# Output banks and side banks that take turns in the latent and memory steps of an attention layer

## The edit

A function gives the output bank of a step: 6 (with 7) for the odd pairs and heads of the latent and memory steps, otherwise 4 (with 5). Side work gets a fourth slot, bank 4, and in the latent and memory steps uses the two banks that the current pair or head does not. A side group must be complete when a pair or head closes; in the step that closes a latent pair no new group is begun. The first value matmuls of a pair or head wait for the side evictions of their own banks, and a side group that takes a former output bank waits for the copy of that bank. The copies on VectorE and the logarithm on ScalarE read the bank that the function names.

```diff
-    pj = Ring(nc, c["sems"], "pj", 3)
-    SIDE = (6, 7, 5)
+    pj = Ring(nc, c["sems"], "pj", 4)
+    SIDE = (6, 7, 5, 4)
...
+    def out_bank(i):
+
+        return 6 if U[i][0] != "sb" and U[i][2] % 2 else 4
...
-        third = True
-        used = [0, 0, 0]
+        banks = (0, 1, 2)
+        used = [0] * len(SIDE)
+        copied = {}
...
-            slot = min(range(3 if third else 2), key=lambda s: used[s])
+            slot = min(banks, key=lambda s: used[s])
...
             wait(e, pj.free[slot], need)
+            if SIDE[slot] in copied:
+                o, value = copied.pop(SIDE[slot])
+                e.wait_ge(s_of[o], value)
             return slot
...
             if opens:
-                wait(e, s_of[0], of0[i][0])
-                if kind != "sb":
-                    wait(e, s_of[1], of0[i][1])
-                if kind == "mem":
-                    wait(e, pj.free[2], pj.frees[2])
+                for o in range(1 if kind == "sb" else 2):
+                    bank = out_bank(i) + o
+                    if bank in copied:
+                        o2, value = copied.pop(bank)
+                        e.wait_ge(s_of[o2], value)
+                    wait(e, pj.free[SIDE.index(bank)], pj.frees[SIDE.index(bank)])
...
-                    m = e.matmul(ps[:, 4 + i2, c0:TG], vm[kb // 4][:, kb % 4, hp, i2:i2 + 2, :].rearrange("p a b -> p (a b)"), a[:, i2, c0:TG], start=opens,
+                    m = e.matmul(ps[:, out_bank(i) + i2, c0:TG], vm[kb // 4][:, kb % 4, hp, i2:i2 + 2, :].rearrange("p a b -> p (a b)"), a[:, i2, c0:TG], start=opens,
                                  stop=closes, skip_group_check=True)
             m.then_inc(s_av, 1)
+            if closes:
+                for o in range(1 if kind == "sb" else 2):
+                    copied[out_bank(i) + o] = (o, of1[i][o])
...
-            third = first[(n, "unit")] < i < after_sb[n] - 2
-            if i == first[(n, "unit")] + 1:
-                wait(e, s_of[1], of0[i][1])
+            if U[i][0] == "sb":
+                banks = (0, 1, 2) if i < after_sb[n] - 2 else (0, 1)
+            elif i + 2 >= after[n]:
+                banks = (2, 3) if i + 2 == after[n] else (2,)
+            else:
+                banks = (2, 3) if out_bank(i) == 6 else (0, 1)
...
             def ready(need):
                 nonlocal spent
+                if closes(i, "mla") and i + 2 < after[n] and need != ("mm", 0):
+                    return False
...
             work.run(ready)
+            if U[i][0] != "sb" and U[i][6] or i == after_sb[n] - 1:
+                work.run(lambda need: need == ("mm", 0))
```

More of the change, by code:

```diff
@@ L696, in values @@
                 for mt in range(2):
-                    e.matmul(ps[:, 4, :], memV[:, mt, hp * 128:(hp + 1) * 128], a[:, mt, :], start=mt == 0, stop=mt == 1)
+                    e.matmul(ps[:, out_bank(i), :], memV[:, mt, hp * 128:(hp + 1) * 128], a[:, mt, :], start=mt == 0, stop=mt == 1)
                 for mt in range(2):
-                    m = e.matmul(ps[:, 5, :], ones, a[:, mt, :], start=mt == 0, stop=mt == 1)
+                    m = e.matmul(ps[:, out_bank(i) + 1, :], ones, a[:, mt, :], start=mt == 0, stop=mt == 1)
             else:
                 for i2 in range(2):
-                    m = e.matmul(ps[:, 4 + i2, c0:TG], vm[kb // 4][:, kb % 4, hp, i2:i2 + 2, :].rearrange("p a b -> p (a b)"), a[:, i2, c0:TG], start=opens,
+                    m = e.matmul(ps[:, out_bank(i) + i2, c0:TG], vm[kb // 4][:, kb % 4, hp, i2:i2 + 2, :].rearrange("p a b -> p (a b)"), a[:, i2, c0:TG], start=opens,
                                  stop=closes, skip_group_check=True)
             m.then_inc(s_av, 1)
+            if closes:
+                for o in range(1 if kind == "sb" else 2):
+                    copied[out_bank(i) + o] = (o, of1[i][o])
         def sums(i):
@@ L857, in norm @@
                 wait(e, s_om, nm0[i])
-                e.activation(out=nrm[:], in_=ps[:, 5, :], func=AF.Ln).then_inc(s_of[1], 1)
+                e.activation(out=nrm[:], in_=ps[:, out_bank(i) + 1, :], func=AF.Ln).then_inc(s_of[1], 1)
                 e.wait_ge(s_of[1], of1[i][1])
@@ L1191, in output @@
                 wait(e, s_om, nm0[i])
-                e.tensor_copy(out=oc[:], in_=ps[:, 4, :]).then_inc(s_of[0], 1)
+                e.tensor_copy(out=oc[:], in_=ps[:, out_bank(i), :]).then_inc(s_of[0], 1)
             else:
@@ L1195, in output @@
                 oa, ob = outs_of(i)
-                e.tensor_copy(out=oa[:], in_=ps[:, 4, :]).then_inc(s_of[0], 1)
-                e.tensor_copy(out=ob[:], in_=ps[:, 5, :]).then_inc(s_of[1], 1)
+                e.tensor_copy(out=oa[:], in_=ps[:, out_bank(i), :]).then_inc(s_of[0], 1)
+                e.tensor_copy(out=ob[:], in_=ps[:, out_bank(i) + 1, :]).then_inc(s_of[1], 1)
                 if hp < 3 or i == NU - 1:
@@ L1478, in bank_free @@
             e.wait_ge(s_a, NU - (NU - 1 - bank // 2) % 2)
-        elif bank < 6:
+        else:
             for o in range(2):
[L1481 to L1484, removed]
+                e.wait_ge(s_of[o], of1[NU - 1][o] - (bank < 6))
+            for slot in (2, 3) if bank < 6 else (0, 1):
+                e.wait_ge(pj.free[slot], pj.frees[slot])
     def weights_dead(e):
```

## The computation

```python
proj = jnp.einsum('bsd,de->bse', rms_norm(x, ln_mix_pre[l]), w_in[l])
c_q, c_kv, k_r, sb_qkv, q_m, gate_logits = jnp.split(proj, IN_SPLITS, axis=-1)
o_mla = causal_softmax_attention(q_full, k_full, v_mla, (MLA_NOPE + MLA_ROPE) ** -0.5)
o_sb = stick_breaking_attention(sq[:, :, 0], sk[:, :, 0], sv[:, :, 0], SB_DIM ** -0.5)
o_mem = memory_cross_attention(q_m.reshape(b, s, MEM_HEADS, MEM_DIM), mkv[:, :, 0], mkv[:, :, 1], MEM_DIM ** -0.5)
for i, o in enumerate((o_mla, o_sb, o_mem)):
    yb = gates[:, :, i] * jnp.einsum('bsc,cd->bsd', o, w_branch_out[l, i])
    merged = yb if merged is None else merged + yb
x = x + rms_norm(jnp.einsum('bsd,de->bse', merged, w_out[l]), ln_mix_post[l])
h = rms_norm(x, ln_mlp_pre[l])
u = jnp.square(jax.nn.relu(jnp.einsum('bsd,df->bsf', h, w_mlp_up[l])))
x = x + rms_norm(jnp.einsum('bsf,fd->bsd', u, w_mlp_down[l]), ln_mlp_post[l])
```

## The kernel as it stood

| | us |
|---|---|
| time before, median of 3 (2961.38 to 2963.26) | 2961.92 |
| the profiled execution's own time | 2963.66 |
| its span on the slowest core | 2962.0 |
| TensorE busy | 2749.9 (93%) |
| ScalarE busy | 1689.8 (57%) |
| VectorE busy | 1308.0 (44%) |

### Its profile

One profiled execution on the slowest core, in us unless ns is written; L12 is line 12 of the kernel. 1 busy time (PEld: TensorE's weight loads), 2 busy tenths in 40 slices (PEclk: granted clock), 3 DMA queues, 4 the chain that ended last, 5 costly groups with the idle time before them and its releaser, 6 DMA issues.

```text
span 2962.0 us, 48778 instructions; the slowest of 8 cores (2952.0 to 2962.0 us)
## 1 busy us (share of the span) xinstructions
PE 2749.9 (93%) x15600; PEld 1372.0 (46%) x15600; DVE 1308.0 (44%) x2318; ACT 1689.8 (57%) x2575; POOL 484.7 (16%) x463
## 2 busy tenths in 40 slices
PE   4979898888898889899899999999999999999998
PEld 2433333322433333323344444444666666666665
DVE  5664544544456454543353333335433433433433
ACT  2378898999757899899953333333333333333332
POOL 1101010000010101011134444444200100100100
PEclk8999999999999999999999999999999999999999
DMA  8635375333273436134772222236421121221110
GB/s 175 117 82 101 72 122 87 64 62 64 65 134 71 103 65 96 36 69 72 151 151 94 93 93 93 93 114 207 144 56 37 51 58 37 52 57 37 51 43 29
DMA packets 148640, 251.54 MB, mean 85 GB/s; under 512 B 42736, under 2 KB 82800, under 8 KB 146352
## 3 DMA queue, kind: packets, MB, share of 16 engines
q0 software_dynamic: 56272, 103.01, 21.6%
q1 hardware_dynamic: 92128, 145.41, 16.1%
HBM read 266.56 MB, written 72.22 MB: 114 GB/s over the span
## 4 chain that ended last, share of the span: by engine, by line
PE 74%; ACT 11%; issue 8%; DVE 4%; DMA 2%; POOL 0%; DVEq 0%; SPq 0%; ACTq 0%; POOLq 0%
PE ps L1903 15%; PE ps L1934 15%; PE ps L1594 9%; PE ps L466 6%; PE ps L1598 5%; PE ps L1579 4%; PE ps L702 3%; PE ps L671 3%; ACT t_ef L891 3%; ACT t_aT L871 3%; ACT t_scr L883 2%; PE ps L719 2%; PE ps L715 2%; PE ps L661 2%; PE ps L693 2%
## 5 line engine op out<-in xcount | busy, mean ns | idle before, releaser
L1963 ACT ACTIVATE t_rl<-ps 128x256 bf16<-128x256 f32 x512 | 194.9, 384 | 579.2 <-PE ps L1903 550.4
L1903 PE MATMUL ps<-t_h2T,t_wup 128*128 128x256 bf16 x4096 | 522.8, 273 | 0.0
L1934 PE MATMUL ps<-t_wdn,t_uT 128*128 128x512 bf16 x2028 | 512.6, 379 | 0.0
L1903 PEld LDWEIGHTS ps<-t_h2T,t_wup 128*128 128x128 bf16 x4096 | 400.8, 98 | 145.1
L2033 DVE TENSOR_TENSOR t_uT<-t_rl 128x256 bf16<-128x256 bf16 x512 | 217.9, 433 | 554.2 <-ACT t_rl L1963 540.8
L466 PE MATMUL ps<-t_hT,t_wch 128*128 128x512 bf16 (+1 forms) x1376 | 345.4, 380 | 13.1 <-DMA t_wch<-w 6.3
L891 ACT ACTIVATE t_ef<-ps 128x1024 f32<-128x1024 f32 (+2 forms) x320 | 289.7, 905 | 92.6 <-PE ps L665 67.3
L1594 PE MATMUL ps<-t_hTc,t_wg 128*128 128x512 bf16 x1344 | 317.5, 379 | 0.0
L1638 ACT ACTIVATE t_gt<-ps,t_cols 128x512 f32<-128x512 f32 x168 | 115.3, 687 | 352.8 <-PE ps L1594 352.0
L871 ACT ACTIVATE t_aT<-ps 128x1024 bf16<-128x1024 f32 (+2 forms) x320 | 290.0, 906 | 25.1 <-PE ps L719 25.1
L883 ACT ACTIVATE t_scr<-t_ef 128x1024 bf16<-128x1024 f32 (+2 forms) x320 | 299.9, 937 | 0.0
(11 more groups left out here) (177 smaller groups left out, 3100.3 us busy)
## 6 DMA issues: line engine op xcount, KB each, us to landing
t_wch<-w POOLq DMA_DIRECT2D x132, 256.0 KB, 5.0
t_rx<-x SPq DMA_DIRECT2D x32, 512.0 KB, 8.3
out<-t_rx SPq DMA_DIRECT2D x32, 512.0 KB, 3.3
t_x<-out SPq DMA_DIRECT2D x16, 1024.0 KB, 5.8
out<-t_x SPq DMA_DIRECT2D x15, 1024.0 KB, 4.2
t_og<-oscr SPq DMA_DIRECT2D x8, 1536.0 KB, 12.0
hscr<-t_hT SPq DMA_DIRECT2D x8, 1024.0 KB, 3.9
wupscr<-wup POOLq DMA_DIRECT2D x16, 512.0 KB, 9.7
```

The source lines that it names most:

```text
L1903: m = e.matmul(ps[:, slot, 0:UT], wup[f // 4][:, k, (f % 4) * 128:(f % 4 + 1) * 128], h2T[n % 2][:, k, :], start=k == 0, stop=k == 7)
L1934: m = e.matmul(ps[:, 4 + z, :], uT[j % NU_T][:, tb * 128:(tb + 1) * 128], wdn[f // 4][:, f % 4, half * 512:(half + 1) * 512], start=f == 0 ...
```

## A guess before measuring

The prediction took TensorE to set the pace in latent and memory steps, ScalarE in stick-breaking steps. From 22.4 us saved, 7 and 3.5 came off, about 12 us, taken as 9: 2953 us, range 2943 to 2964.

## Timing with the edit

Run time stayed within half a per cent, up by 0.26%.

| | before | after |
|---|---|---|
| time, median of 8 runs each, us | 2963.48 | 2973.27 |
| ratio of the times, 95% interval | | 1.0026 [1.0015, 1.0037] |
| profiled execution: own time, us | 2963.66 | 2973.15 |
| its span on the slowest core, us | 2962.0 | 2971.6 |

The change makes the kernel slower by 0.26%, about 7.7 us (0.0026 x 2962).

A forecast was written before the change was run, and what follows sets the result against it.

The forecast's parts named there:

- TensorE sets the pace in the latent and memory steps: Attention phase: a full latent step's two score and two value matmuls take about 1.4 us, against ScalarE's 0.90 us exponential.
- The sum: Whole kernel: 22.4 - 7 - 3.5, about 12 us saved, taken as 9 us since some turns into waits for ScalarE.
- The strongest way to a slower kernel: Side work held to turns: 56 hand-overs wait 0.7 us, seven turns 1.4 us each; 49 us paid, time near 2988 us.
- 22.4 us of waits for output copies: TensorE's waits for VectorE's output copies, 14.9 + 2.2 us ahead of latent pairs, 2.4 + 2.9 behind memory copies, would go.
- about a third, 7 us: Latent and memory hand-overs: this much returns, as side work must leave the next pair's banks and closing-step groups are evicted late.
- the stalls behind the exponentials: TensorE's stalls of 37.9 us: part follows a late pair, part takes over from it; counted as zero.
- seven turns of a unit: Start of a new unit: first side groups take banks 6 and 7 during the last pair's copies, about 0.5 us each, 3.5 us.

## Looking back

### Why the prediction was wrong

The change was forecast to bring 9 us (2953 us, range 2943 to 2964, a chance of 0.12 for slower by over 0.2%). It cost 7.7 us: ratio 1.0026 [1.0015, 1.0037].

**The main cause.** The loss is made in the memory heads. A unit (512 queries) has stick-breaking steps, then 4 memory heads, then the latent pairs, and side work for the coming unit is woven in between. For the output banks to take turns in the memory heads, a begun group of side matmuls has to be finished before a head takes its bank, and the head's values wait until VectorE has evicted it. With the turns left to the latent pairs, and that rule taken out of the memory heads, the loss is gone (ratio 0.9994 [0.9985, 1.0004]); from there to the change it is 9.5 us. The rule put alone into the kernel before, with all banks as they were, costs 5.9 us (1.0020 [1.0009, 1.0030]), the larger part. The rest lies, as far as the timelines show, where the rule meets the turns: it puts more side matmuls ahead of the first head than by itself (12 and not 9 in unit 1), and heads of unit 4 wait for side evictions. With the turns and the rule in the memory heads alone the kernel took 2977.20 us in one run, 14.7 us above before.

**That TensorE sets the pace in the latent and memory steps** was the step that failed. It added four mean durations of matmuls, 347 and 344 ns, to 1.4 us a latent step against 0.90 us of ScalarE. But matmuls overlap. In unit 2 of the kernel before, in latent steps without side work, timeline of ScalarE and TensorE:

```profile
515.95 7.39 ACT L873 ACTIVATE t_aT<-ps 128x1024 bf16<-128x1024 f32 x9 [1.53 <-PE ps L671]
...
517.12 0.59 PE L671 MATMUL ps<-t_qh,t_kk 128*128 128x512 bf16 x2
...
517.55 0.59 PE L702 MATMUL ps<-t_aT,t_vm 128*128 128x512 bf16 x2
...
518.03 0.59 PE L671 MATMUL ps<-t_qh,t_kk 128*128 128x512 bf16 x2
```

The two score and two value matmuls are two pairs of 0.43 us, 0.86 us together; the steps follow each other 0.91 us apart, ScalarE's nine exponentials run without a gap, and the idle time is TensorE's. In these steps ScalarE sets the pace.

In the memory heads of unit 1 it does so too: a logarithm and an exponential of the norm, the statistics of the coming unit and a coming step's exponential follow each other without a gap, 3.17 us a step before and 3.16 after. Time that TensorE saves there is worth nothing, and anything put ahead of the first head's values delays ScalarE at full price. The last stick-breaking step took 12 side matmuls and not 8, ScalarE idled 4.57 us and not 3.44 ahead of the first logarithm, and the memory stage grew by 1.1 us. Inside the heads, side matmuls had lain in the shadow of ScalarE.

Unit 4 is the exception: its memory heads are full of side work. There the values of two heads waited 0.76 and 0.88 us for side evictions from their banks, and ScalarE idled 4.98 us ahead of one logarithm, behind work of VectorE that stood behind side evictions. Its memory and latent stages together took 48.9 us before, 49.0 with the latent turns alone, 49.1 under the rule alone, 53.5 after the change and 55.4 with the turns and the rule in the memory heads alone: there the turns cost, and the rule by itself does not. Over the kernel the memory stages grew from 106.8 to 118.0 us.

**The sum had no term for the memory heads.** The forecast took waits of TensorE away, 22.4 us, and put 7 and 3.5 us back. The matmuls that the rule moves ahead of a head, although the rule stood in the diff, and the place of side evictions on VectorE were not priced: 11.2 us of memory stages. The strongest way to a slower kernel in the forecast named the same family of costs, holding side work to turns, but priced it as one eviction of 0.7 us at every hand-over.

**That 22.4 us of waits for output copies would go** was right for the waits: 1.2 us were left. The time followed them only in part. That this is so because ScalarE set the pace where they stood fits the timelines, but no run shows it by itself.

**That about a third, 7 us, would come back as waits for side evictions** was too much for the waits named: 3.9 us.

**That the stalls behind the exponentials count as zero** hid a conversion: they rose from 37.9 to 63.2 us. In the latent stages part of the saved waits came back there. Of the 22.4 us, the latent stages kept 8.3, or 11.5 with latent turns alone. In the memory heads of units 1, 2, 3 and 5 the new stalls were a sign and no cost: with matmuls in their place, the stages took as long as in the change to 0.01 us, the stalls of the kernel came down to 37.6 us and its time did not fall (1.0034 [1.0021, 1.0047]).

**That seven turns of a unit would cost 3.5 us, as side groups in banks 6 and 7 wait for copies,** had about the right size and the wrong place. The stick-breaking stages grew by 5.1 us. In units 2, 3 and 6 a step went from 2.67 to 3.67 us, since the last latent steps used bank 5 twice in a row and the second group waited 0.86 us for the eviction of the first. With bank 4 in the step before, these steps took 2.67 us again.

**A rival, TensorE's clock.** The granted clock is at one of two levels in the profiled executions, 2.4 or 1.2 GHz, and the change spent 51.6 us a core at the lower one against 29.8 before; 7.5 us of the difference lie in the memory stages and 10.0 in the latent ones, where TensorE stands still between matmuls. One memory stage, unit 1's, stood at a granted clock of 0.90 with gaps and at 1.00 with the gaps filled by extra matmuls. The Trainium skill ("TensorE: Matmul & The Clock Gate", Part 1: The HAM clock gate) says that the lower clock is the default and that activity releases it; these two traces agree. By an estimate from the 21.8 us more at half rate, the clock could be worth up to 10.9 us. But with the half clock back at 34.1 us the kernel was no faster. The memory stages of units 1, 2, 3 and 5 were not shorter for it; the latent stages of units 1 and 5 were, by 0.9 us each, and the extra matmuls cost 1.5 us in the memory stages of units 6 and 7. So the clock is a companion of the loss in the memory heads and about 1.8 us of the change's latent stages. In the stick-breaking stages the filling took no half clock away (7.8 us a core in the change, 10.5 with it, 1.3 before), and its price there stays open.

**Still open.** The latent turns alone shortened the latent stages by 11.5 us and the kernel by nothing that can be measured. The sums of the stages (-3.2 us) agree with the ratio (-1.8 us, interval -4.4 to +1.2). With another bank in the last step but one of a unit, and the last side group left open, the stick-breaking stages came back to 891.2 us, but the latent ones grew to 370.6; which steps of side work move between the stages, and why nothing is left, was not followed to its end. Nor was it followed why unit 4 gets back in its latent stage what it loses in its memory stage under the rule alone (4.2 us lost, 4.0 regained), and does not after the change.

### What to carry to other kernels

Ask for each kind of step which engine sets its pace, and do so inside the stretch where the change acts: a wait of TensorE in a step paced by ScalarE is free to keep and worth nothing to remove. Read an engine's time per step from the starts in a timeline and not from a sum of mean durations: for four matmuls of 128x512 the sum gave 1.4 us and the timeline 0.86. When buffers are to take turns, price the rule that makes the turn possible (what must be finished, and when) before the wait that the turn removes: here the rule alone cost 5.9 us. When a wait disappears from the list, look at which wait grew, and compare the lengths of stages, not sums of idle time.

### What the runs showed of the hardware

A stretch of TensorE at half clock costs less than its length suggests, if another engine sets the pace there: between the change and the same with its idle memory steps filled, the memory stage of unit 1 lost all of its 3.5 us a core of half clock and took 14.81 us in both; over the kernel 17.5 us a core of half clock went away, and the ratio to before went from 1.0026 to 1.0034, with intervals that overlap. Matmuls in a row overlap in the records: a latent step's four matmuls of 128x512 stand as two rows of 0.59 us with 0.43 us between their starts (517.12 and 517.55), 0.86 us of TensorE together. What the lower clock does to the instructions is plain in the timeline of unit 1: two memory value matmuls of 128x512 took 0.59 us at 304.55, at 2.4 GHz, and 1.06 us at 313.10, in a stretch at 1.2 GHz from 310.0 to 316.8.
